# Output projection, norm, router and first gather of a hybrid block by token halves

**Trace summary.** The page is one execution under the profiler, slowest core; times in us unless marked ns, Lnnn a source line. Parts: engine busy times, 40 slices in busy tenths (PEclk is TensorE's granted clock), DMA queues, the critical chain, the costliest instruction groups (busy, mean ns, idle before and its releaser), DMA issues.

```text
span 1281.0 us, 13404 instructions
## 1 busy us (share of the span) xinstructions
PE 1166.8 (91%) x5111; PEld 490.2 (38%) x5111; DVE 391.3 (31%) x898; ACT 141.9 (11%) x326; POOL 56.2 (4%) x62
## 2 busy tenths in 40 slices
PE   7979999999899999889898989898989889898987
PEld 4434444544543433324242424233342424242422
DVE  6997777411342311203030303021120303030203
ACT  2111133501100100000010101000000000010101
POOL 5560000000000000000000000000000000000000
PEclk9989899999799999999999999999999999999989
DMA  9423232885289999999999999999999999999991
GB/s 304 149 67 127 71 99 66 318 305 202 97 362 427 427 427 428 428 428 428 428 427 429 427 428 427 429 427 429 428 428 429 428 428 428 430 427 428 430 425 55
DMA packets 49343, 440.99 MB, mean 344 GB/s; under 512 B 5013, under 2 KB 5218, under 8 KB 23202
## 3 DMA queue, kind: packets, MB, share of 16 engines
q1 hardware_dynamic: 47962, 439.77, 83.3%
q0 software_dynamic: 592, 0.67, 0.3%
q10 hardware_dynamic: 760, 0.15, 0.1%
HBM read 439.54 MB, written 1.05 MB: 344 GB/s over the span
## 4 chain that ended last, share of the span: by engine, by line
PE 59%; DMA 31%; DVE 6%; ACT 1%; issue 1%; SPq 0%; DVEq 0%; ACTq 0%
DMA ring<-in_w_exp 31%; PE pair L1545 17%; PE bank L1507 13%; PE bank L1239 10%; PE t_bank L1459 3%; PE pair L1239 3%; PE y_bank L1459 2%; PE pair L1478 2%; PE bank L1524 1%; PE bank L1288 1%; PE bank L1275 1%; PE t_bank L1478 1%; PE y_bank L1478 1%; DVE small L754 1%; DVE tmp L754 1%
## 5 line engine op out<-in xcount | busy, mean ns | idle before, releaser
L1507 PE MATMUL bank<-ring,zT 128*64 128x512 f32 x2032 | 476.2, 621 | 81.0 <-DMA ring<-in_w_exp 81.0
L1507 PEld LDWEIGHTS bank<-ring,zT 128*64 128x64 f32 x2032 | 153.1, 142 | 402.9 <-issue 317.3
L1129 DVE TENSOR_SCALAR uu<-bank 128x512 f32<-128x512 f32 x32 | 22.1, 692 | 701.4 <-PE bank L1507 701.4
L1545 PE MATMUL pair<-ring,sg 128*64 128x512 f32 x1016 | 223.3, 594 | 0.0
L1239 PE MATMUL bank<-ring,hT 128*128 128x512 f32 x288 | 131.1, 609 | 0.0
L1545 PEld LDWEIGHTS pair<-ring,sg 128*64 128x64 f32 x1016 | 72.1, 137 | 146.7 <-issue 146.7
L711 ACT ACTIVATE sg<-uu 128x512 f32<-128x512 f32 x32 | 20.2, 630 | 570.8 <-DVE uu L1129 570.8
L1239 PEld LDWEIGHTS bank<-ring,hT 128*128 128x128 f32 x288 | 55.0, 195 | 69.5 <-issue 69.4
L1239 PE MATMUL pair<-ring,hT 128*128 128x512 f32 x128 | 56.7, 595 | 0.0
L725 ACT COPY sg<-pair 128x512 f32<-128x512 f32 x32 | 18.7, 585 | 206.1 <-PE pair L1545 206.1
L1459 PEld LDWEIGHTS t_bank<-sg,qs 128*128 128x128 f32 x256 | 32.9, 204 | 13.8 <-issue 13.8
(11 more groups left out here) (309 smaller groups left out, 799.8 us busy)
## 6 DMA issues: line engine op xcount, KB each, us to landing
ring<-in_w_exp SPq DMA_DIRECT2D x180, 2048.0 KB, 25.5
ring<-in_w_in SPq DMA_DIRECT2D x22, 1024.0 KB, 5.2
ring<-in_w_exp SPq DMA_DIRECT2D x21, 1024.0 KB, 7.7
ring<-in_w_proj_attn SPq DMA_DIRECT2D x4, 1024.0 KB, 9.5
ring<-in_w_out SPq DMA_DIRECT2D x4, 1024.0 KB, 5.4
ring<-in_w_proj_ssm SPq DMA_DIRECT2D x2, 1024.0 KB, 9.1
mats<-in_b_exp SPq DMA_DIRECT2D x128, 2.0 KB
x_acc<-in_x SPq DMA_DIRECT2D x1, 1024.0 KB, 5.0
```

The source lines that it names most:

```text
L1129: V.tensor_scalar(ga, hid[:, :, :, 0], 7.0, None, ALU.min).then_inc(g_ready, 1)
L1507: ins = T.matmul(hid[n][h, :], xT[:, k, h], w1_piece(i, k, x, odd)[:, N * n:N * n + N], start=False, stop=(k == W1P - 1))
L1545: ins = T.matmul(ps_y[h, c, :], actT[:, f, h], w_, start=(f == 0), stop=(f == KT - 1))
```

**Starting point.**

| | before |
|---|---|
| median of 3 runs | 1283.38 us (1281.26 to 1285.19) |
| profiled execution: its own time | 1282.73 us |
| profiled execution: span in the profile | 1281.0 us |
| busy share: TensorE, VectorE, ScalarE | 91%, 31%, 11% |
| HBM read | 439.54 MB, 344 GB/s over the span |
| chain that ended last | TensorE 59%, DMA 31%, VectorE 6% |

**Task.**

```python
def rms_norm(x, gain, eps=NORM_EPS):
    xf = x.astype(jnp.float32)
    y = xf * lax.rsqrt(jnp.mean(xf * xf, axis=-1, keepdims=True) + eps)
    return (y * gain.astype(jnp.float32)).astype(x.dtype)

def clamped_swiglu_expert(xb, w1, b1, w2, b2):
    h = xb @ w1 + b1
    gate = jnp.minimum(h[..., ::2], SWIGLU_LIMIT)
    up = jnp.clip(h[..., 1::2], -SWIGLU_LIMIT, SWIGLU_LIMIT)
    glu = gate * jax.nn.sigmoid(SWIGLU_ALPHA * gate)
    return ((up + 1.0) * glu) @ w2 + b2

def moe_ffn(h, w_router, b_router, w1, b1, w2, b2):
    ...
    logits = (xt @ w_router + b_router).astype(jnp.float32)
    top_vals, top_idx = lax.top_k(logits, TOP_K)
    gates = jax.nn.softmax(top_vals, axis=-1)
    ...          # tokens sorted by expert, each expert run on its tokens, results added by gate

def reference(x, ...):
        ...
        merged = (jax.nn.sigmoid(g_ssm) * (ssm_out @ w_proj_ssm[l])
                  + jax.nn.sigmoid(g_attn) * (attn_out @ w_proj_attn[l]))
        x = x + merged @ w_out[l]
        h2 = rms_norm(x, norm2_gain[l])
        x = x + moe_ffn(h2, w_router[l], b_router[l], w_exp1[l], b_exp1[l], w_exp2[l], b_exp2[l])
    return x
```

**Modification.** The products of `w_out` go by token half: all four pieces for half 0 first, interleaved with those of half 1. The norm, the transposes, the router, the top four, the ranks, the selection and the gather of the first pair are each done for half 0 and then for half 1, with half 0's steps put among half 1's products. The gain of the second norm is multiplied into `w_r` once, early, so that the transposed activations are copied plainly. The gates and the expert counts are made after the gather: their VectorE work after `take_x(0)`, their TensorE work (`finish_routing`) in the middle of the first pair's products. The bias products of the first layer go ahead of the wait for the gathered tokens. The piece of `w_exp2` that lies in `hT` is another one, and the loads of the second matrix of pair 0 wait for `w1_used` 1, 2, 3 and 4, where they waited for 2 and 4.

```diff
@@ SyncE
             for i in range(P_WOUT, N_PIECES):
                 stream_piece(i)
+            sp.wait_ge(mT_ps, 4)
+            for k3 in (2, 3):
+                w1_load(sp, 0, 1, k3, 1, 0)
             for i, (k, x) in zip(range(P_WOUT, N_PIECES), ((7, 0), (6, 1), (7, 1), (6, 0))):
                 sp.wait_ge(piece_used, i + 1)
                 w1_load(sp, 0, x, k, x, 0)
-                if i == P_WOUT:
-                    sp.wait_ge(mT_ps, 4)
-                    for k3 in (2, 3):
-                        w1_load(sp, 0, 1, k3, 1, 0)
             ...
-            sp.wait_ge(logit_ps, 1)
-            w2_load_half(sp, 0, 0, 0, w2_piece(0, 0, 0, 0, 0))
+            sp.wait_ge(logit_ps, 2)
+            w2_load_half(sp, 0, 0, 1, w2_piece(0, 0, 0, 1, 0))
             ...
+            sp.wait_ge(w1_used, 1)
+            for x in range(2):
+                w2_load_half(sp, x, 0, 0, w2_piece(0, 0, x, 0, 0))
             sp.wait_ge(w1_used, 2)
-            w2_load_half(sp, 0, 0, 1, w2_piece(0, 0, 0, 1, 0))
+            w2_load_half(sp, 1, 0, 1, w2_piece(0, 0, 1, 1, 0))
             for half in range(2):
-                w2_load_half(sp, 1, 0, half, w2_piece(0, 0, 1, half, 0))
-            sp.wait_ge(w1_used, 4)
-            for half in range(2):
+                sp.wait_ge(w1_used, 3 + half)
                 w2_load_half(sp, 0, 1, half, w2_piece(0, 1, 0, half, 0))
@@ ScalarE
-            act.wait_ge(x1_ready, 2)
             for tt in range(TT):
-                nc.scalar.activation(sg[:, 1, tt, 0:N], x_acc[:, tt, 0:N], ACT.Square,
+                act.wait_ge(x1_ready, 2 * tt + 1)
+                nc.scalar.activation(sg[:, 1, 0, 0:N], x_acc[:, tt, 0:N], ACT.Square,
                                      accum_out=x1_parts[:, tt:tt + 1]).then_inc(x1_sq, 1)
             ...
+                for half in range(2):
+                    act.wait_ge(h2T_ps, 2 * tt + half + 1)
+                    nc.scalar.copy(hT[:, 4 * half:4 * half + 4, P * tt:P * tt + P],
+                                   bank23[:, half, :].rearrange("p (k n) -> p k n", k=4)).then_inc(h2T_ready, 1)
+                act.wait_ge(x1_ss, tt + 1)
+                nc.scalar.activation(x_std[:, tt:tt + 1], x_ss[:, tt:tt + 1], ACT.Sqrt, bias=eps, scale=1.0 / D).then_inc(x1_std, 1)
@@ VectorE
             dve.wait_ge(misc_in, 16 * 6)
+            mark(mul(w_r[:, :, :], w_r[:, :, :], pcol[:, G2:G2 + KT].unsqueeze(2).to_broadcast([P, KT, E])))
             ...
+            def rank_and_select(tt):
+                dve.wait_ge(picked, tt + 1)
+                dve.wait_ge(rank_ps, tt + 1)
+                ...
+                for x in range(2):
+                    V.tensor_scalar(sel[:, tt, SLOT * x:SLOT * x + SLOT], iota[:, 0:SLOT], rank_m[:, tt, x:x + 1], None,
+                                    ALU.is_equal).then_inc(sel_ready, 1)
+
+            add_x1(0, 0)
+            add_x1(0, 1)
+            square_sum(0)
+            inverse_root(0)
+            normed(0)
+            add_x1(1, 0)
+            choose(0)
+            add_x1(1, 1)
+            square_sum(1)
+            rank_and_select(0)
+            inverse_root(1)
+            choose(1)
+            normed(1)
+            rank_and_select(1)
             ...
-            select(0, (0, 1), (0, 0))
             take_x(0)
+            dve.wait_ge(gexp, 2)
+            ...                    # the sums, the gates and the counts, as before
             block_work(0, (0, 1), (0, 0), False, False)
@@ TensorE
+            def w_out_products(kh, n, tt):
+                w_ = piece(P_WOUT + 2 * kh + n)
+                for k in range(4):
+                    ins = T.matmul((pair, bank01)[n][:, tt, :], hT[:, 4 * kh + k, P * tt:P * tt + P], w_[:, k, :],
+                                   start=(kh == 0 and k == 0), stop=(kh == 1 and k == 3))
+                ...
-            w_out_products(0, 0)
-            turn_merged(1)
-            w_out_products(0, 1)
-            pe.wait_ge(mT_ready, 4)
-            w_out_products(1, 0)
-            w_out_products(1, 1, lambda: turn_x1(0))
-            router(0)
-            turn_x1(1)
-            router(1).then_inc(logit_ps, 1)
-            ...                    # ranks of both halves, counts, turned gates
-            gather(0)
+            w_out_products(0, 0, 0)
+            w_out_products(0, 1, 0)
+            turn_merged(1)
+            w_out_products(0, 0, 1)
+            pe.wait_ge(mT_ready, 4)
+            w_out_products(1, 0, 0)
+            w_out_products(1, 1, 0)
+            w_out_products(0, 1, 1)
+            turn_x1(0, 0)
+            turn_x1(0, 1)
+            w_out_products(1, 0, 1)
+            router(0)
+            w_out_products(1, 1, 1)
+            turn_x1(1, 0)
+            ranks(0)
+            turn_x1(1, 1)
+            router(1)
+            first_gather(0)
+            ranks(1)
+            first_gather(1)
+
+            def finish_routing():
+
+                T.matmul(count_bank, ones[:, :], pick[:, 0, :], start=True, stop=False)
+                T.matmul(count_bank, ones[:, :], pick[:, 1, :], start=False, stop=True).then_inc(rank_ps, 1)
+                pe.wait_ge(gates_ready, 2)
                 for tt in range(TT):
-                    ...
+                    ins = T.transpose(pair[0:E, 0, P * tt:P * tt + P], route[:, 1, tt, :], ident[:, :])
+                ins.then_inc(gT_ps, 1)
+                pe.wait_ge(picked, 3)
@@ TensorE, block_work
-                pe.wait_ge(xT_ready, 2 * i + 1)
                 ...                    # the waits and the bias products
+                pe.wait_ge(xT_ready, 2 * i + 1)
                 for k in range(W1P):
                     if k == W1P // 2:
                         pe.wait_ge(xT_ready, 2 * i + 2)
+                        if not later:
+                            finish_routing()
```

More of the change, by code:

```diff
@@ L232, in hybrid_block @@
         x1_sq = sem("x1_sq")
-        x1_first = sem("x1_first")
+        x1_ps = sem("x1_ps")
         x1_ss = sem("x1_ss")
@@ L274, in hybrid_block @@
         bu_bank, yo_bank = bank[2], bank[3]
+        rank_bank, count_bank = bank01[:, 0, 0:2 * E], pair[:, 1, 0:E]
         def col(a, n=1):
@@ L363, in w2_piece @@
         def w2_piece(i, m, x, half, odd):
-            if is_first(i) and (m, x, half) == (0, 0, 0):
+            if is_first(i) and (m, x, half) == (0, 0, 1):
                 return hT[:, :, :].rearrange("p a b -> p (a b)").rearrange("p (k n) -> p k n", k=2)
@@ L1011, in _ @@
                                         ALU.add).then_inc(merged_s, 1)
[L1013 to L1030, removed]
@@ L1031, in _ @@
-            dve.wait_ge(x1_std, 1)
-            step(V.reciprocal(x_rs, x_std))
             logit, ex, gt, eq, cum, pick, misc = [route[:, i, :, :] for i in range(7)]
             rank_m, gate = gt, ex
-            dve.wait_ge(logit_ps, 1)
-            for tt in range(TT):
-                mark(V.scalar_tensor_tensor(logit[:, tt, :], pair[:, tt, 0:E], x_rs[:, tt:tt + 1], misc[:, 0, :], ALU.mult,
-                                            ALU.add))
-            sync()
-            for tt in range(TT):
-                mark(V.max(top8[:, tt, :], logit[:, tt, :]))
@@ L1043, in _, with add_x1 @@
[L1043 to L1046, removed]
+            def add_x1(tt, n):
+                if tt == 0:
+                    dve.wait_ge(x1_ps, n + 1)
+                else:
+                    dve.wait_ge(piece_used, P_WOUT + 3 + n)
+                xs = x_acc[:, tt, N * n:N * n + N]
+                V.tensor_tensor(xs, xs, (pair, bank01)[n][:, tt, :], ALU.add).then_inc(x1_ready, 1)
@@ new lines, in square_sum @@
+            def square_sum(tt):
+                dve.wait_ge(x1_ready, 2 * tt + 2)
+                step(V.tensor_tensor_reduce(out=sg[:, 1, 0, N:2 * N], in0=x_acc[:, tt, N:2 * N], in1=x_acc[:, tt, N:2 * N],
+                                            scale=1.0, scalar=0.0, op0=ALU.mult, op1=ALU.add,
+                                            accum_out=x1_parts[:, 2 + tt:3 + tt]))
+                dve.wait_ge(x1_sq, tt + 1)
+                V.tensor_tensor(x_ss[:, tt:tt + 1], x1_parts[:, tt:tt + 1], x1_parts[:, 2 + tt:3 + tt], ALU.add).then_inc(x1_ss, 1)
@@ new lines, in inverse_root, with normed, choose @@
+            def inverse_root(tt):
+                dve.wait_ge(x1_std, tt + 1)
+                step(V.reciprocal(x_rs[:, tt:tt + 1], x_std[:, tt:tt + 1]))
+            def normed(tt):
+                V.tensor_scalar(h2[:, tt, :], x_acc[:, tt, :], x_rs[:, tt:tt + 1], None, ALU.mult).then_inc(h2_ready, 1)
+            def choose(tt):
+                dve.wait_ge(logit_ps, tt + 1)
+                step(V.scalar_tensor_tensor(logit[:, tt, :], pair[:, tt, 0:E], x_rs[:, tt:tt + 1], misc[:, 0, :], ALU.mult,
+                                            ALU.add))
+                step(V.max(top8[:, tt, :], logit[:, tt, :]))
@@ L1049, in _ @@
                                      accum_out=over[:, tt:tt + 1]))
[L1050 to L1080, removed]
```

(101 more changed lines are left out.)

**After the run.** Change in run time: -0.72%.

The changed kernel takes 1273.78 us, median of 4 runs (1273.38 to 1277.18), against 1284.29 us (1281.26 to 1285.45, 4 runs) of the kernel before on the same chip. The ratio is 0.9928 with a 95% interval of 0.9903 to 0.9953, so it is faster by 6.0 to 12.5 us, with 9.2 us the likeliest (the two medians of four runs differ by 10.5 us). The forecast of 1278.9 us (1275.8 to 1282.6) had the direction and half of the size.

What follows compares the result with a forecast made beforehand. The DMA engines' saturated weight stream bounds the kernel from about 366 us, so pair 0's gain reaches the end: 6.1 earlier start - 1.3 - 0.3 = 4.5 us, giving 1278.9 us (range 1275.8 to 1282.6).

Steps and rivals of the forecast that it cites:

- What bounds the end: From about 366 us DMA engines read experts' weights at 426 GB/s without a gap; stream start and end move with pair 0.
- The count behind the last output product, at full clock: Between last output product and pair 0: logits 3, top four 2.5, ranks and selection 1.8, gather 2, biases 1.0; 10.3 us.
- the clock will probably be low again ... I add 2.7 us: Between last output product and pair 0: low clock again, adding 2.7 us; pair 0 starts near 335.1 us, 6.1 earlier.
- Work put back inside pair 0: Count products and turned gates ahead of pair 0's sixth step: 12 narrow instructions at 0.107 us, costing 1.3 us.
- The router's weights multiplied early: Early multiplication of the router's weights was to cost some 0.3 us.
- Buffers freed one step earlier: Freeing a buffer one step earlier brings nothing, since pair 0's second matrix was in time.
- The strongest way to a slower kernel: Low clock on pair 0's first wide products, doubling each step, costing 6 us or more; time near 1286 us.

**Why the direction was right and the size was half.**

The main cause of the measured gain of 9.2 us (6.0 to 12.5) is the shorter way from the output projection to the first expert products, 50.0 us before and 41.0 after. Of these 9.0 us, up to 5.8 come from the new order. While TensorE still runs half 1's output products, half 0 is already normed and routed and its top four are chosen (at 321.5 us; the last product ends at 323.2). Its ranks and selection lie under half 1's router, and its gather fills the time in which VectorE chooses half 1's top four. The other 3.15 us, or a little more, come from TensorE's clock. Before, TensorE waited 1.22 and then 2.92 us behind the products, and the clock was at its lower level (1.2 GHz of 2.4) for most of the time from 324 to 338 us. These are windows of the kernel before (length, busy time and instructions of TensorE, its weight loads, VectorE, ScalarE and GpSimd, then granted clock, DMA share, GB/s):

```profile
324.00:328.00 4.00, 3.32 (x16) 3.19 (x16) 0.50 (x3) 1.65 (x3) 0.00 (x0) 0.57 0.19 72
328.00:332.00 4.00, 1.52 (x7) 1.52 (x8) 3.80 (x23) 0.53 (x2) 0.00 (x0) 0.50 0.75 258
332.00:336.00 4.00, 2.84 (x13) 2.39 (x14) 1.81 (x10) 1.64 (x2) 0.00 (x0) 0.50 0.01 4
```

With the order of the kernel before kept, and only extra products put into TensorE's waits until the clock stayed full, the way took 46.85 us. Beside that trace the changed kernel's is shorter by 2.9 us up to half 1's logits (0.5 of it the extra products' own doing), by 1.0 in the top four, by 1.9 in ranks, gates and selection, and by 1.9 in the gather; 1.8 us of half 0's router among the products come off: 5.8 us. The parts of the change that make up this sum were not separated further, except for the later gates and counts (0.7 us of the way to pair 0, more than given back inside pair 0).

- **What bounds the end.** The prediction said that the stream of the experts' weights is saturated from pair 1 on, starts on TensorE's progress in pair 0, and so hands on whatever pair 0 gains. Right: over eight kernels (before, after and six variants) whose pair 0 ended its first-matrix products 69.3 to 77.6 us after the first output product, the time from there to the end of TensorE's last wait for weights was 872.3 to 873.0 us. One reading was incomplete: the DMA engines were said to stand idle ahead of the stream because no slot was free. For the last 3.2 us of that time (362.1 to 365.3 us before) a slot was free, and the queue was issuing eight small bias loads. That piece is the same in both kernels, so the forecast did not suffer. The page "DMA: Bandwidth & Descriptors" of the Trainium skill (section "Where 436 GB/s comes from") puts the limit of the ports at 435 GB/s. The stream's 427 to 429 GB/s, in windows of 100 us from 400 to 1200 us, lie just below. The same section says that for transfers from HBM the HBM side binds, at about 358 GB/s per core. This kernel, on one core, does not agree, and here the measurement decides.
- **The count behind the last output product, at full clock.** The prediction added up what follows the last output product: half 1's logits, its top four, ranks and selection, the second gather and the biases. Predicted 3 + 2.5 + 1.8 + 2 + 1.0 = 10.3 us, measured 3.2 + 1.9 + 1.75 + 2.1 + 1.0 = 10.0 (323.2 to 333.2 us). The last product ended 1.8 us later within the stage through half 0's router, where 1.7 was said, and 1.0 us later again because the whole stage began later.
- **The step that failed: "the clock will probably be low again ... I add 2.7 us".** The term was nothing. With the work of half 0 between, TensorE never stood still for more than 1.12 us at a time in the stage, and the granted clock was 1.00 in each window of the stage. The prediction read the low clock of the kernel before as a cost that stays. It was a cost of the very waits that the change filled: extra products in those waits brought 3.15 us even in the old order. Without the term the forecast would have been 4.5 + 2.7 = 7.2 us, or 1276.2 us, against 7.5 us that the traces give the change (below). The other 2.4 us to the measured 1273.8 lie outside the stage by the traces, and their cause stays open. The page "TensorE: Matmul & The Clock Gate" of the Trainium skill (sections "Part 1: The HAM clock gate" and "HAM oscillation") says that the clock follows how busy TensorE has been, at one of two levels, and advises, for thin matmuls that wait for DMA, to order the loop so that it stays warm. On the two levels the traces agree: the same 16 router instructions took 1.71 us at a granted clock of 1.00 and 3.33 us at about 0.5.
- **Work put back inside pair 0.** Predicted 1.3 us for twelve narrow instructions, measured 1.14 (28.75 us for 27.61). The number is near by luck: the trace has six such instructions and a wait of 0.13 us for VectorE, together a stop of 0.91 us, and 0.2 us that no row accounts for. Making the gates and counts ahead of the gather instead lengthened the way to pair 0 by 0.69 us and ended pair 0's first products 0.44 us earlier. This part of the change is slightly at a loss by the traces and no part of the gain.
- **The router's weights multiplied early.** Predicted 0.3 us. The instruction took 0.43 us and put VectorE's chain back by 0.40; the stage began 1.0 us later in the profiled run. The rest arose later and is not explained, but it is no chance: the stage began at 291.1 to 291.2 us in two profiles with the old order and at 292.1 to 292.2 in three with the new one.
- **Buffers freed one step earlier.** "Brings nothing": with the old waits and the old buffer put back the kernel took 1273.83 us (ratio to the kernel before 0.9921, 0.9890 to 0.9951), as with the new ones (1273.78 us), and in the traces pair 0's first-matrix products ended 69.79 and 69.77 us after the first output product.
- **The strongest way to a slower kernel,** a low clock lying on pair 0's wide products, did not come about: pair 0's first products ran at a granted clock of 1.00. Even where the clock fell again, with half 0's gather moved into the last wait, it was back ahead of pair 0.
- **What the cause does not cover.** By the traces the change is worth 9.0 - 1.1 - 0.4 = 7.5 us. The profiled pair differs by 9.5: 2.2 more lie in the tail and 0.5 in the stream, and 0.6 went at the start. In the tail 32 products behind the last wait for weights took 8.81 us before and 7.11 after, at clocks of 0.79 and 1.00 in the windows over them. The two rows, before and after:

```profile
1241.62 8.81 PE bank L1507 x32
1234.28 7.11 PE bank L1550 x32
```

They took 8.81 us in all three profiles of the kernel before and its variants, and 7.11 in three and 8.5 in two of the changed kernel and its variants, always behind a wait of 2.6 us. So this may be chance, but is not shown to be. The lowest of the four runs of each, taken together, differ by 1281.26 - 1273.38 = 7.9 us, but the lowest of 39 runs of the kernel before lies only 1280.43 - 1273.38 = 7.0 us above. Where the medians' further 1 to 2 us come from stays open; the interval allows that they are chance.

**What to carry to other kernels.**

Where a stage is a chain of small steps between engines, halve it so that one half's small steps lie under the other half's large products, and count the clock with it: when TensorE's waits go, the low clock that they brought goes too, so price the new timeline at the clock that its own waits will earn, not at the one seen before. This kernel, which ends in a saturated stream, handed on the time by which the stream started earlier, and gained nothing from transfers that merely got out of the way sooner. To learn what a low clock costs, fill TensorE's waits with products that nobody reads, and check in the windows that the clock really held before reading the time.

**What the runs showed of the hardware.**

- The extra work made a kernel faster: two products of 0.86 us in a wait of 1.92 us shortened the stage by 1.53 us, since the gather behind them ran at 1.0 us a group and not at 1.9.
- The fall of the clock came after short waits. In the kernel before it came behind a wait of 1.22 us, with 0.9 us of narrow transposes ahead of it. In the changed kernel with the late gather one wait of 1.92 us, behind narrow router products, was followed by the low level, while in the changed kernel itself waits of up to 1.12 us between groups of narrow work left it at 1.00. In the kernel before with six extra products it held through a wait of 0.26 us and fell behind one of 0.87 us followed by another of 0.17.
- The same wait did not always bring the same fall. Ahead of the last expert products all eight profiles have a wait of 2.59 to 2.63 us behind wide products: in five of them the clock fell and the 32 products took 8.5 to 8.8 us, in three it stayed and they took 7.11. So a single profile shows that the clock fell behind a wait, not that it always will.
- Early in the span the same low clock cost more or less by where it fell. In five of the eight profiled executions it came at 146.5 to 147.6 us, on products that were slower for it (the first group 1.6 to 1.8 us for 1.06), and TensorE then waited no more than 0.42 us up to 172 us. In the other three the clock was still full there. TensorE was done early, waited 3.2 us for VectorE, and the low clock came behind that wait, on the next products (2.0 us for 1.06). These three, kernels with extra products and without, began the output stage 2.5 to 4.4 us later. With the 1.7 us of the tail this could make most of the spread of one kernel's runs (1280.4 to 1287.8 us for the kernel before), which is not shown. Even with ten runs a side the intervals here were 3.6 us wide or more, so a difference of 3 us is seen better in the traces.
